# Folding the delta rule's side stages into its solve and scan, and stacking the indexer's split operands on 96 rows

## The edit

**Indexer.** `qT` becomes an fp32r tile of 96 rows: for the queries high part, high part again, and rest; for the key high part, rest, and high part again. One fp32r product over 96 rows takes the place of the fp32 product over 32. ACT's copy becomes the rounding to the high part. DVE gains nine subtractions of 32x512 (the rest) and POOL nine copies per layer. A flip now waits for the subtraction of the flip two before it.

**Solve.** What `delta_inputs` did rides in `delta_solve`: ACT's and DVE's small factors at its start, two of DVE's eight scalings (128x1024) after each of the first body's levels 1 to 4, POOL's four of `tail_k` behind its levels 2 to 5, and w's products in two lots of four heads, at the start of the second body and behind its end. Only `gz` is loaded here.

**Scan.** `delta_scan` leaves out the products with the zero state in tile 0 and the state's last update in tile 3. Norm, gate and turning of tile t are done during tile t+1, those of tile 3 behind the scan. SP loads the first units of w_proj_gdn and x here, ACT and DVE split the first unit. `merged` is loaded in `rows_product`.

```diff
--- before.py
+++ after.py
...
+        self.qT = core.over(f"indexer_{core.nc.get_next_instruction_name()}", WORK_AT + scratch + TT * T, IDX_HEADS + 1, T)
...
+    def parts(self, n):
+        hi, twice, lo = (self.qT[IDX_DIM * r:IDX_DIM * (r + 1), n, :] for r in range(3))
+        return (hi, twice, lo) if n < IDX_HEADS else (hi, lo, twice)
...
-                pe.wait_ge(self.copied, n - 1)
+                pe.wait_ge(self.rested, n - 1)
...
-                pe.wait_ge(self.copied, IDX_HEADS + 1)
+                pe.wait_ge(self.rested, IDX_HEADS + 1)
+                pe.wait_ge(self.doubled, IDX_HEADS + 1)
             if n >= 2:
                 pe.wait_ge(self.relued, n - 1)
-            nc.tensor.matmul(core.bank(6 + n % 2)[:, 0:nk], self.qT[0:IDX_DIM, h, t * P:(t + 1) * P],
-                             self.qT[0:IDX_DIM, IDX_HEADS, 0:nk], start=True, stop=True).then_inc(self.dotted, 1)
+            nc.tensor.matmul(core.bank(6 + n % 2)[:, 0:nk], self.qT[0:3 * IDX_DIM, h, t * P:(t + 1) * P],
+                             self.qT[0:3 * IDX_DIM, IDX_HEADS, 0:nk], start=True, stop=True).then_inc(self.dotted, 1)
...
-            nc.scalar.copy(self.qT[0:IDX_DIM, n, :], core.bank(6 + n % 2)[0:IDX_DIM, :]).then_inc(self.copied, 1)
+            nc.scalar.activation(self.parts(n)[0], core.bank(6 + n % 2)[0:IDX_DIM, :], ACT.Copy).then_inc(self.rounded, 1)
...
+            for n in self.flips_at(s, m):
+                hi, twice, lo = self.parts(n)
+                dve.wait_ge(self.rounded, n + 1)
+                nc.vector.tensor_tensor(lo, self.core.bank(6 + n % 2)[0:IDX_DIM, :], hi.bitcast(F32), ALU.subtract
+                                        ).then_inc(self.rested, 1)
...
+        for n in range(IDX_HEADS + 1):
+            hi, twice, lo = self.parts(n)
+            pool.wait_ge(self.rounded, n + 1)
+            self.core.nc.gpsimd.tensor_copy(twice, hi).then_inc(self.doubled, 1)
...
+    def scale(self, dve, n):
+        t = n // 2
+        if n == 0:
+            dve.wait_ge(self.factor_ready, 1)
+        if n % 2 == 0:
+            to, src, f = self.k_in, self.k_tok, self.both
+        else:
+            to, src, f = self.v_tok, self.v_tok, self.beta_tok
+        self.core.nc.vector.tensor_tensor(self.heads(to, t), self.heads(src, t), self.over(f, t), ALU.mult
+                                          ).then_inc(self.scaled_dve, 1)
+    def scale_tail(self, pool, t):
+        if t == 0:
+            pool.wait_ge(self.rest_raised, 1)
+        self.core.nc.gpsimd.tensor_tensor(self.heads(self.tail_k, t), self.heads(self.k_tok, t), self.over(self.to_end, t),
+                                          ALU.mult).then_inc(self.scaled_pool, 1)
+    def multiply(self, pe, h, bank):
+        if h == 0:
+            pe.wait_ge(self.scaled_dve, 2 * TT)
+        for t in range(TT):
+            i = slice(t * P, (t + 1) * P)
+            mm = self.core.nc.tensor.matmul(self.core.bank(bank)[:, i], self.k_in[:, t, h * G_DIM:(h + 1) * G_DIM],
+                                            self.inverse_T[:, h, i], start=True, stop=True)
+        mm.then_inc(self.w_ready, 1)
...
+                    if i == 0 and 2 <= l < 2 + TT:
+                        side.scale_tail(pool, l - 2)
...
+                        if i and l == 0:
+                            pe.wait_ge(finished, u + 1)
+                            side.multiply(pe, u, WIDE + u)
...
-                            pe.wait_ge(finished, WIDE * (i - 1) + u + 1)
+                            pe.wait_ge(side.w_stored, u + 1)
...
+            for u in range(WIDE):
+                pe.wait_ge(finished, WIDE + u + 1)
+                side.multiply(pe, WIDE + u, u)
...
+            side.raise_sums(act)
             for i in bodies:
+                for u in range(WIDE if i else 0):
+                    side.store(act, u, WIDE + u)
...
+                    for n in range(2 * (l - 1), 2 * l) if i == 0 and l <= TT else ():
+                        side.scale(dve, n)
...
+            load_following(core, sp, sems, following, (0, 0))
+            for dst, view in loads:
+                sp.dma_start(dst, view).then_inc(extra_in, 16)
+            sp.wait_ge(extra_in, 16 * len(loads))
...
+            for t in range(TT):
+                pool.wait_ge(out_stored, G_HEADS * (t + 1))
+                nc.gpsimd.tensor_tensor(gz[:, t, :], gz[:, t, :], o[:, t, :], ALU.mult).then_inc(gated, 1)
...
+                if t:
+                    nc.tensor.matmul(b, q_T[:, h, s], state[:, h, :], start=True, stop=False)
+                nc.tensor.matmul(b, attn_T[:, h, s], fresh[:, n % 2, :], start=(t == 0), stop=True).then_inc(out_ready, 1)
+                if t < last:
+                    if n >= 2:
+                        pe.wait_ge(state_ready, n - 1)
+                    nc.tensor.matmul(core.bank(4 + n % 2)[:, 0:G_DIM], tail_k[:, t, h * G_DIM:(h + 1) * G_DIM],
+                                     fresh[:, n % 2, :], start=True, stop=True).then_inc(step_ready, 1)
+            def turn(t):
+                pe.wait_ge(scaled, t + 1)
+                for g in range(2):
+                    if t:
+                        pe.wait_ge(turned_stored, 2 * t + g - 1)
+                    for k in range(4):
+                        mm = nc.tensor.transpose(core.bank(6 + g)[:, k * P:(k + 1) * P],
+                                                 gz[:, t, (4 * g + k) * P:(4 * g + k + 1) * P], ident)
+                    mm.then_inc(turned, 1)
...
+                if t and h == G_HEADS - 1:
+                    turn(t - 1)
...
+            def after(t):
+                act.wait_ge(mean_ready, t + 1)
+                nc.scalar.activation(ms[:, t, 1, :], ms[:, t, 0, :], ACT.Sqrt).then_inc(root_ready, 1)
+            def square(t):
+                act.wait_ge(out_stored, G_HEADS * (t + 1))
+                if t:
+                    act.wait_ge(summed, t)
+                nc.scalar.activation(sq, o[:, t, :], ACT.Square).then_inc(squared, 1)
+            def keep(t):
+                for g in range(2):
+                    act.wait_ge(turned, 2 * t + g + 1)
+                    nc.scalar.activation(o_T[:, 4 * g:4 * g + 4, t * P:(t + 1) * P],
+                                         core.bank(6 + g).rearrange("p (k i) -> p k i", k=4), ACT.Copy, scale=gain_col
+                                         ).then_inc(turned_stored, 1)
...
+                if t == 1 and h == 0:
+                    round_following(core, act, sems, following, 0, 1)
+                if t and h == 2:
+                    square(t - 1)
+                if t and h == 5:
+                    after(t - 1)
+                if t >= 2 and h == 0:
+                    keep(t - 2)
+            square(last)
+            keep(last - 1)
+            after(last)
+            keep(last)
...
+            def total(t):
+                dve.wait_ge(squared, t + 1)
+                nc.vector.tensor_reduce(ms[:, t, 0, :], by_head(sq), AX_X, ALU.add).then_inc(summed, 1)
+                dve.wait_ge(summed, t + 1)
+                nc.vector.tensor_scalar(ms[:, t, 0, :], ms[:, t, 0, :], 1.0 / G_DIM, EPS, ALU.mult, ALU.add
+                                        ).then_inc(mean_ready, 1)
+            def scale(t):
+                dve.wait_ge(root_ready, t + 1)
+                nc.vector.reciprocal(ms[:, t, 2, :], ms[:, t, 1, :]).then_inc(inverted, 1)
+                dve.wait_ge(inverted, t + 1)
+                dve.wait_ge(gated, t + 1)
+                nc.vector.tensor_tensor(by_head(gz[:, t, :]), by_head(gz[:, t, :]),
+                                        ms[:, t, 2, :].unsqueeze(2).broadcast_to([P, G_HEADS, G_DIM]), ALU.mult
+                                        ).then_inc(scaled, 1)
...
+                if t == 1 and h == 0:
+                    rest_following(core, dve, sems, following, 0)
+                if t and h == 3:
+                    total(t - 1)
+                if t and h == 6:
+                    scale(t - 1)
+            total(last)
+            scale(last)
...
+    minus_w_T, tail_k, o, o_T = k_T, core.cut(H_AT, TT, D), k_tok, q_T
+    delta_solve(core, ident, masks, couple_T, inverse_T, [(gz, gz_dram)], k_tok=k_tok, v_tok=v_tok, beta_tok=beta_tok,
+                sums_tok=sums_tok, last_sum=last_sum, k_in=core.cut(X_AT, TT, D), tail_k=tail_k, minus_w_T=minus_w_T,
+                factor=core.work(24576, 3, TT, G_HEADS))
+    delta_scan(core, ident, q_T, v_tok, tail_k, inverse_T, minus_w_T, attn_T, last_decay, o, gz, o_T, cols[:, 4 * KD:4 * KD + 1],
+               [(core.x, x_dram)], first_rows(w_proj_g))
...
-                 prepared=SPLIT, following=first_rows(w_out), loads=[(gate, gate_dram)],
+                 prepared=SPLIT, following=first_rows(w_out), loads=[(merged, merged_dram), (gate, gate_dram)],
```

More of the change, by code:

```diff
@@ L3524, in delta_solve @@
+def delta_solve(core, ident, level_masks, couple_T, inverse_T, loads, **inputs):
     nc = core.nc
@@ L3602, in _ @@
```

(33 more changed lines are left out.)

129 lines of the change are left out of this document (63 added, 66 removed).

## The program it belongs to

```python
dots = jnp.einsum('bqhd,bsd->bqhs', iqb, ik) * (IDX_DIM ** -0.5)     # 8 heads, 32 features, one shared key
score = jnp.einsum('bqhs,bqh->bqs', jax.nn.relu(dots), w)
score = jnp.where(admissible[None], score, -jnp.inf)
_, idx = lax.top_k(score, topk)
```

```python
rhs = concatenate([vc * bc[..., None], kc * (bc * exp(gc))[..., None]], axis=-1)
t = lax.linalg.triangular_solve(eye + amat, rhs, lower=True, unit_diagonal=True)
u, w = t[..., :GDN_HEAD_V], t[..., GDN_HEAD_V:]
v_new = u - w @ state
o = (qc * exp(gc)) @ state + qk @ v_new
new_state = state * exp(gc_last) + (kc * exp(gc_last - gc)).T @ v_new
# then: o = o * rsqrt(mean(o * o) + EPS) * norm_w * silu(z); merged += sigmoid(gate) * (o @ w_proj_gdn)
```

## Baseline

| | before |
|---|---|
| median of three runs | 3535.96 us |
| the profiled execution, its span | 3540.47 us, 3538.5 us |
| PE busy | 3199.2 us (90%) |
| DVE busy | 1781.1 us (50%) |
| ACT busy | 1233.5 us (35%) |
| POOL busy | 245.1 us (7%) |
| mean granted TensorE clock | 0.948 |

### Profiler output for the unedited kernel

The page is one execution under the profiler, slowest core; times in us unless marked ns, Lnnn a source line. Parts: engine busy times, 40 slices in busy tenths (PEclk is TensorE's granted clock), DMA queues, the critical chain, the costliest instruction groups (busy, mean ns, idle before and its releaser), DMA issues. The chain is left out here.

```text
span 3538.5 us, 41175 instructions
## 1 busy us (share of the span) xinstructions
PE 3199.2 (90%) x15670; PEld 2648.1 (75%) x15670; DVE 1781.1 (50%) x2633; ACT 1233.5 (35%) x1681; POOL 245.1 (7%) x229
## 2 busy tenths in 40 slices
PE   5848899999976999999787999999999998699997
PEld 4638788787766888887676888878777898588886
DVE  3255466635666433345765434385456344553333
ACT  2024333324345322233353222346344543232222
POOL 0001000000400000003100000001000171100000
PEclk8978999999987999999898999999999999899998
DMA  3220223222112233232113332233133310333221
GB/s 104 63 71 1 84 95 98 87 90 84 60 26 61 95 95 95 95 97 72 38 25 104 95 95 95 95 103 112 60 119 138 125 48 1 119 99 101 98 95 48
DMA packets 179715, 290.77 MB, mean 82 GB/s; under 512 B 11581, under 2 KB 112528, under 8 KB 179049
## 3 DMA queue, kind: packets, MB, share of 16 engines
q1 hardware_dynamic: 179561, 288.71, 25.2%
HBM read 268.61 MB, written 10.60 MB: 79 GB/s over the span
## 5 line engine op out<-in xcount | busy, mean ns | idle before, releaser
L623 DVE TENSOR_TENSOR w_lo<-ring,w_hi 128x2048 fp32r<-128x2048 f32 (+1 forms) x209 | 477.7, 2286 | 612.1 <-ACT w_hi L617 612.0
L343 PE MATMUL psum<-h_hi,w_hi 128*128 128x512 f32 x1824 | 717.9, 394 | 2.2 <-SPq L126 1.5
L344 PE MATMUL psum<-h_lo,w_hi 128*128 128x512 f32 x1824 | 710.9, 390 | 0.0
L345 PE MATMUL psum<-h_hi,w_lo 128*128 128x512 f32 x1824 | 710.8, 390 | 0.0
L617 ACT ACTIVATE w_hi<-ring 128x2048 fp32r<-128x2048 f32 (+1 forms) x209 | 396.2, 1896 | 640.0 <-PE psum L345 629.2
L343 PE MATMUL psum<-s_hi,w_hi 128*128 128x512 f32 x1088 | 434.5, 399 | 50.1 <-DVE w_lo L623 26.4
L345 PE MATMUL psum<-s_hi,w_lo 128*128 128x512 f32 x1088 | 431.6, 397 | 0.0
L344 PE MATMUL psum<-s_lo,w_hi 128*128 128x512 f32 x1088 | 430.5, 396 | 0.0
L343 PEld LDWEIGHTS psum<-h_hi,w_hi 128*128 128x128 f32 x1824 | 343.0, 188 | 82.5 <-issue 10.1
L344 PEld LDWEIGHTS psum<-h_lo,w_hi 128*128 128x128 f32 x1824 | 343.0, 188 | 72.6 <-issue 2.4
L345 PEld LDWEIGHTS psum<-h_hi,w_lo 128*128 128x128 f32 x1824 | 342.9, 188 | 72.2
(11 more groups left out here) (405 smaller groups left out, 3928.2 us busy)
## 6 DMA issues: line engine op xcount, KB each, us to landing
ring<-in_w_in SPq DMA_DIRECT2D x66, 1024.0 KB, 5.1
ring<-in_w_up SPq DMA_DIRECT2D x44, 1024.0 KB, 5.2
ring<-in_w_down SPq DMA_DIRECT2D x33, 1024.0 KB, 4.9
ring<-in_w_gate SPq DMA_DIRECT2D x22, 1024.0 KB, 5.3
ring<-in_w_ffn_in SPq DMA_DIRECT2D x22, 1024.0 KB, 5.1
ring<-in_w_out SPq DMA_DIRECT2D x16, 1024.0 KB, 5.0
ring<-in_w_ffn_down SPq DMA_DIRECT2D x11, 1024.0 KB, 4.9
second_k_hi<-second_k_hi SPq DMA_DIRECT2D x16, 256.0 KB, 4.8
```

The costliest lines, as they stand in the source:

```text
L343: nc.tensor.matmul(bank, l_hi, r_hi, start=start, stop=False)
L344: nc.tensor.matmul(bank, l_hi, r_lo, start=False, stop=False)
L345: return nc.tensor.matmul(bank, l_lo, r_hi, start=False, stop=stop)
L623: self.core.nc.vector.tensor_tensor(lo, self.core.raw(s, a)[:, :, 0:n], hi.bitcast(F32), ALU.subtract).then_inc(r.split[s], 1)
```

## A guess before measuring

PE was taken to bound indexer and solve, a chain of engines most stages from solve to projection. Savings of 32.5 (indexer) and 36.7 us (solve to projection) made 69.2, so 3467 us; own range 3458 to 3476, wide 3454 to 3486.

## Measured

The kernel now needs 1.6% less time.

| | before | after |
|---|---|---|
| median | 3534.61 us (3531.84 to 3536.29, 4 runs) | 3478.35 us (3466.37 to 3482.37, 4 runs) |
| ratio | | 0.9835, 95% interval 0.9814 to 0.9857 |
| profiled execution, its span | 3540.47, 3538.5 | 3466.37, 3464.6 |
| PE busy | 3199.2 us (90%) | 3150.3 us (91%) |
| DVE busy | 1781.1 us (50%) | 1789.5 us (52%) |

The change is 56 us faster. Forecast were 69, and 3467 us. Two things need explaining: the profiled execution saves 73.9 us of span and the median only 56, and the four executions of the kernel after spread over 16 us where the four before spread over 4.5. (The profiled execution before, 3540.47, is not among its four; the one after is, and it is the fastest.)

The account below looks back on a forecast made before the run.

Parts of the forecast that it names:

- gaps: Indexer rival: the 0.39 us around each of 32 product groups stays, 12.5 us less saved, 3479 us; chance 0.15.
- riders on the path: Scan rival: all work riding in the scan lands on its path, 14.5 us, 3481 us; chance 0.13.
- signs of being wrong: Solve level over 8.9 us, scan steps (tiles 1, 2) over 1.12, or solve-to-projection not 36 us less.
- A scaling waits for at most one POOL instruction: Solve: DVE's scaling waits at most 1.76 us, two take at most 5.7 against 5.52 idle; nothing counted.
- Indexer: Indexer: fp32r products save 34.8 us over two layers, the later third flip costs 2.3; net 32.5 saved.
- Riders: Solve: two DVE scalings and one POOL scaling per level cost nothing; POOL's level 9.25 us; without cover 1.4.
- w between the bodies: Solve: w's 32 instructions take 3.6 us, 2.1 hidden, 1.5 counted as cost (bounds 1.1 and 3.6).
- Scan: Scan: 41.65 us to the last outputs' issue, with tile 0 5.4, PE waits 6.2, weight unit 1.5, table load 0.3.
- Tail: Behind the scan: tile 3 alone takes 5.7 us, then 4.4 to the projection's first matmul.
- Clock up at once: Projection rival: early window no longer at 1.2 GHz, some 2 us; with shorter scan waits 3461 us; chance 0.07.
- DVE-bound indexer: Indexer rival: DVE's chain sets the stage, so only the scan's part remains, 3499 us; chance 0.03.
- slower: Scan rival: PE's waits of 2.15 us take the clock to 1.2 GHz and it stays, 3576 us; chance 0.02.

Follow-up runs that it names:

- experiment 3: The solve's, inputs' and scan's part of the change alone, on the kernel before: 3508.31 us, saves 24.2, ratio 0.9934.
- 4: Changed kernel with the score products read as fp32 instead of fp32r over the same 96 rows: 3499.94 us.
- 9: Changed kernel with the score products in fp32r over the first 32 rows alone: 3486.79 us, single run.
- 10: Changed kernel with the score products in fp32 over the first 64 rows: 3515.27 us, single run.
- 5: Changed kernel with POOL waiting, behind each tail scaling in the solve, for DVE's two scalings of the level before: 3471.29 us, ratio 0.9824.
- 11: Kernel before with the delta rule's part alone, plus POOL's wait for DVE's two scalings: 3504.28 us, saves 32.3, ratio 0.9901.
- 2: Kernel before with the indexer's part of the change alone: 3502.99 us, saves 29.5, ratio 0.9912.
- experiment 6: Changed kernel with POOL's four tail scalings moved from the solve's first body to its second: 3471.17 us, ratio 0.9827.
- 7: On top of experiment 6, the scan's eight transposes of tile t stand two steps into tile t+2: 3466.64 us.
- 8: On top of 7, the indexer's flips spread 2, 2, 2, 2, 1: 3460.80 us, saves 70.7, ratio 0.9795.

## Review

### Why the prediction was right or wrong

The direction held, and so did the wide range, 3454 to 3486. The forecast's own range, 3458 to 3476, was missed by 2, and the size, 69 of which 56 came, did not hold. There is luck in the wide range: it reached to 3486 for gaps and riders on the path (3479 and 3481), neither of which came, and it caught a loss that I had put at nothing.

Of my own signs of being wrong two came. From the solve's first matmul to the projection's it is 34.2 us less and not 36. A level of the solve takes 8.89 where DVE isn't starved, but where it is, PE waits 9.48 in one of them. The third, scan steps above 1.12, didn't come.

**The step that failed** is in the solve: "A scaling waits for at most one POOL instruction", and from it "I count nothing". It was read from one pair of instructions, where POOL had only one to issue. With a queue behind it POOL can keep DVE out for the whole chain. That costs 11.4 us of solve (128.4 against 117.0) where it happens. It did in four of the six traces with this order of the solve, those of experiments 3, 4, 9 and 10, and not in the two profiled executions of the kernel after. Experiments 5 and 11 show it as the cause of a loss: with POOL made to wait, and nothing else altered, it is gone. What decides whether it happens is not settled: DVE asked 0.88 and 0.87 us after POOL's L3582 had begun where it got in, and 0.70, 0.84, 0.52 and 0.48 after it where it didn't. The kernel's other timed executions have no trace. That they are starved is argued from sums: seven of nine lie at 3475.3 to 3484.6, 3479.7 on average, and the two with a trace at 3466.4 and 3467.8. These groups are 12.6 apart, near the 11.4 of a starved solve, and with the wait of 5 no execution is above 3473.0.

By the Trainium skill, "SBUF — State Buffer", "SBUF: two separate sides", whichever of the two starts first has the pair for its instruction and the other blocks until it ends. The runs agree with a lock; they do not agree with the second getting it when that instruction ends.

**Where the rest went.** With the starving mended the saving is 60, by its interval 58 to 67, so 69.2 is still outside. In that kernel's profiled execution the span is 67.3 less than before's, but that this is close to 69.2 is luck. I carried the 4.51 by which before's profiled execution lay over its median as if both kernels had it. It is chance: of the 31 timed executions of the kernel before in all groups 30 were faster than 3540.47, and the profiled execution of 5 lies only 1.7 above its median. Of the 67.3, 7.3 are the difference of these offsets.

The 73.9 that the kernel after's profiled execution saves are 37.3 up to the solve's first transposes, 34.2 from there to the projection, and 2.4 behind it; forecast were 32.5, 36.7 and nothing. The first piece isn't the change's alone. Up to the solve the kernels of 3 and 11 are the kernel before, and their traces reach it at 2823.68 and 2830.28 where before's needs 2832.65. By the clock records of these traces TensorE was at the 1.2 GHz level for 266, 287 and 286 us of that.

So of the 9 that are missing in the medians 2.5 are seen in the traces, between the solve and the projection, and are accounted for below. The rest isn't located; each part alone has its forecast within its interval (2 and 11).

Step by step:
- **Indexer**, 34.8 less 2.3: products cost 0.12, 0.18 and 0.23, the stage went from 143.6 (984.26 - 840.65) to 127.1, 16.5 for 16.25 forecast, the flip was 1.2 late. Alone it gave 29.5. The price was right and its reason wrong: the 0.39 is the rows' and not the type's. The Trainium skill, "TensorEngine Tiling (Array Packing)", "Key Properties", says that a change of the tiling mode drains the engine, and "When to Use Tiling" puts row tiling at contractions of up to 64; experiments 4, 9 and 10 agree with both. That these products do change the mode, no run shows. The rival "gaps stay, because 96 rows are no full array" falls.
- **Riders** of the solve, when DVE isn't starved: hidden, as forecast. A level of POOL is 8.9 where I had 9.25.
- **w between the bodies**: 1.0 for 1.5. At the end 3.5 was right: scan's first matmul 5.0 after the last L3724's start, forecast 6.4 with 1.5 of it in the middle.
- **Scan**, 41.65 to the last outputs: 43.8 (2961.10 - 2917.34). PE's waits are 2.01, 2.01 and 1.75 for 2.15, 2.15 and 1.9, the weight unit costs 1.36 + 0.31 for 1.5. Mis-sized is tile 0: it takes 7.25 for 5.4, since until 2922 the clock is at the lower level. The table load is 1.28 and not 0.3, and ACT was idle, so it costs nothing.
- **Tail**, 5.7 + 4.4: 10.9 (2971.99 - 2961.10), 0.6 of it because the last transposes ran at the lower clock.
- **Riders on the path in the scan** (rival): no; tiles 1 and 2 keep 1.12 per step but for the waits named. (In its sum, 4.0 for three sums of 1.15 and 1.5 beside a table load of 0.3 have no rows; nothing else rests on them.) **Clock up at once** (rival): no, 0.50 in the projection's first window. **DVE-bound indexer**, **no effect**, **slower**: no.

### What to carry to other kernels

Do not count a DVE instruction with two SBUF operands as hidden beside a POOL that has a queue it can run through without a wait. Price it at the whole queue and not at one instruction, or give POOL a wait on DVE: here that wait cost nothing and gave 6 to 8 us. A spread of the timed executions that is wider than the kernel's before is a finding, and the profiled execution may be the lucky one: compare its time with the others before a difference of spans is explained. A product that uses a part of the array's rows should be measured over more rows in the same type before the type is blamed. A sum worked out from one profiled execution is compared with medians only together with the scatter of single executions, here 5 to 9 us in one group of the kernel before.

### What the runs showed of the hardware

- DVE's two-operand SBUF instruction was held off for 14.9 us by eleven back-to-back POOL instructions of 1.3 to 2.0 us (experiment 3), and for 9.2 by couplings alone (experiment 6). In the seven traces in which it happened (3, 4 and 6 to 10) it was done 1.1 us after POOL's chain had ended. DVE's subtractions with a PSUM operand took 0.69 beside the same POOL.
- Products over 32 rows (fp32 and fp32r) and over 64 rows (fp32), among full ones, cost 0.39 to 0.41 us per group more; over 96 rows at most 0.03, although these don't fill the array either.
- Stacking high and low parts on 96 rows gives all three terms at 0.24 us a pair, less than the one term over 32 rows in fp32r (0.63).
